# Token landing buffers per kind of expert block, scores per 64-row half, a 64-row tile on two array halves, and modulation weights in two loads

**Profiler page.** One profiled execution on the slowest core, in us unless ns is written; L12 is line 12 of the kernel. 1 busy time (PEld: TensorE's weight loads), 2 busy tenths in 40 slices (PEclk: granted clock), 3 DMA queues, 4 the chain that ended last, 5 costly groups with the idle time before them and its releaser, 6 DMA issues.

```text
span 1754.8 us, 31381 instructions
## 1 busy us (share of the span) xinstructions
PE 1290.4 (74%) x12095; PEld 705.4 (40%) x12095; DVE 733.4 (42%) x1371; ACT 430.8 (25%) x998; POOL 466.4 (27%) x470
## 2 busy tenths in 40 slices
PE   3998988689548987884279698876973888778710
PEld 1444444334425554452145344443452554344400
DVE  1499436533422221121939962553434221112146
ACT  1322234400113222232122223441010222222210
POOL 0245211227211111112416431111640111111144
PEclk9899989889579999997679899996965999999865
DMA  9674210320467789879725521014034886984941
GB/s 340 240 290 166 88 69 13 105 96 39 159 261 300 276 353 407 315 272 399 266 98 192 191 82 69 18 36 165 35 146 168 331 331 240 408 325 138 371 160 54
DMA packets 114231, 351.50 MB, mean 200 GB/s; under 512 B 8814, under 2 KB 9240, under 8 KB 114126
## 3 DMA queue, kind: packets, MB, share of 16 engines
q1 hardware_dynamic: 95294, 290.80, 43.6%
q0 software_dynamic: 14272, 46.85, 7.4%
q10 hardware_dynamic: 4560, 12.46, 2.1%
HBM read 320.80 MB, written 29.28 MB: 200 GB/s over the span
## 4 chain that ended last, share of the span: by engine, by line
PE 49%; DVE 25%; DMA 13%; issue 4%; ACT 4%; POOL 2%; SPq 1%; DVEq 1%; POOLq 0%; ACTq 0%
PE pair L1640 15%; PE pair L1451 9%; PE pair L1589 8%; PE pair L1651 6%; DMA reg_m<-h_scratch,slot_now 5%; DVE reg_m L1025 4%; DVE ring L1025 4%; PE pair L1432 2%; PE pair L1548 2%; DVE reg_m L1347 2%; PE pair L1540 1%; DVE reg_m L1350 1%; DMA ring<-in_w_down 1%; DVE ring L1067 1%; DMA reg_w<-in_w_down 1%
## 5 line engine op out<-in xcount | busy, mean ns | idle before, releaser
L1640 PE MATMUL pair<-ring,reg_m 128*32 128x256 f32 x4672 | 275.8, 395 | 67.7 <-DVE reg_m L1315 46.1
L1640 PEld LDWEIGHTS pair<-ring,reg_m 128*32 128x32 f32 x4672 | 158.4, 114 | 181.6 <-issue 95.4
L1320 DVE TENSOR_TENSOR reg_m<-reg_m,pair 128x128 f32<-128x128 f32 x95 | 27.3, 287 | 402.7 <-ACT reg_m L874 402.7
L882 ACT ACTIVATE reg_m<-pair 32x256 f32<-32x256 f32 x380 | 142.9, 376 | 178.8 <-PE pair L1651 117.4
L1451 PE MATMUL pair<-ring,reg_w 128*128 128x512 f32 (+1 forms) x352 | 157.5, 603 | 22.9 <-DVE ring L995 22.9
L666 POOL COPY slot_now<-slot_token 128x1 int32 (+1 forms) x66 | 12.3, 186 | 540.3 <-DVE reg_m L1315 429.1
L1651 PE MATMUL pair<-ring,reg_m 128*32 128x256 f32 x2336 | 134.5, 380 | 17.3 <-DVE reg_m L1324 17.3
L1589 PE MATMUL pair<-ring,reg_m 128*128 128x512 f32 (+1 forms) x320 | 142.0, 605 | 0.0
L1432 PE MATMUL pair<-reg_w,ring 128*128 128x512 f32 x256 | 118.0, 615 | 2.9 <-issue 2.9
L564 POOL TENSOR_TENSOR ring<-ring 128x606 f32<-128x606 f32 x64 | 112.7, 1761 | 14.7 <-ACT ring L739 9.9
L670 POOL DMA_INDIRECT reg_m<-h_scratch,slot_now x95 | 91.8, 966 | 62.6 <-POOL slot_now L666 52.5
(11 more groups left out here) (301 smaller groups left out, 1684.7 us busy)
## 6 DMA issues: line engine op xcount, KB each, us to landing
ring<-in_w_gate SPq DMA_DIRECT2D x18, 2048.0 KB, 9.7
ring<-in_w_up SPq DMA_DIRECT2D x18, 2048.0 KB, 13.2
ring<-in_w_down SPq DMA_DIRECT2D x18, 2048.0 KB, 11.5
ring<-in_w_ada SPq DMA_DIRECT2D x14, 2048.0 KB, 12.8
reg_w<-in_w_gate SPq DMA_DIRECT2D x14, 2048.0 KB, 11.3
reg_w<-in_w_up SPq DMA_DIRECT2D x14, 2048.0 KB, 11.7
reg_w<-in_w_down SPq DMA_DIRECT2D x14, 2048.0 KB, 11.3
reg_w<-in_w_ada SPq DMA_DIRECT2D x10, 2048.0 KB, 18.0
```

The source lines that it names most:

```text
L882: ins = A(y_row[b][:, q * Q:(q + 1) * Q], bank(2 + b)[q * TILE:(q + 1) * TILE, 0:Q], ACT.Copy)
L1640: ins = mm(bank(b)[q * TILE:(q + 1) * TILE, 0:2 * P].rearrange("p (s c) -> p s c", s=2), tok_t[b][:, k, :], both[:, :, c:c + P], start=(k ...
```

**Timings so far.**

| | us |
|---|---|
| median of three runs | 1747.47 (1746.56 to 1754.83) |
| the profiled execution | 1756.51 |
| its span | 1754.8 |
| PE busy | 1290.4 (74%) |
| DVE busy | 733.4 (42%) |
| POOL busy | 466.4 (27%) |
| ACT busy | 430.8 (25%) |

**Computes.**

```
mod = silu(c) @ w_ada + b_ada            # shift, scale, gate, twice
h = x * (1 + sc_a) + sh_a
q, k, v, u = split(h @ w_in)             # 512 + 512 + 512 + 1024 columns
q, k = partial_rope(q), partial_rope(k)
a = softmax(q1 k1) - lam * softmax(q2 k2)  # two maps a head, chunk mask for the prompt
o = rms_norm(a @ v) ; cv = silu(layer_norm(conv31(glu(u))))
x = layer_norm(alpha * x + g_a * (concat(o, cv) @ w_out))
h = x * (1 + sc_f) + sh_f
x = layer_norm(alpha * x + g_f * moe(h)) # 16 experts of 1024 -> 512 -> 1024, 2 a token
```

**Patch.**

- Landing: four buffers, one for s-even, one for s-odd, two for r-blocks; semaphores gathered and turned for each kind; a gather waits for the last transposition of its own kind alone and GpSimd no longer waits for its data. DVE waits for its transposition and then counts turned. PE reads the table ahead, inside the loop of the s-blocks.
- Scores: the matmul takes 64 rows of q_t and of the keys for each map; q_pad, its semaphore and GpSimd's copies are gone. GpSimd then only stores v.
- Tile 4: q, k and v are projected as two halves of 256 columns into partitions 0 to 63 and 64 to 127, the output projection as two halves of 512 columns likewise; ACT and DVE read them in two pieces.
- x is turned into banks 0 to 5 in turn (XT_BANK), the wait for the columns stands ahead of the third tile.
- Layer 0's first four loads of w_ada come in two parts each; the first half of the first modulation waits for the first parts only. The loads of w_in's columns 3 and 4 change places.

Unshown are renamed arguments, declarations, and in DVE's and ACT's reads of x the bank number (XT_BANK[t], XT_BANK[t] + 1); ACT's evictions at L777 and L846 call leave_rows.

```diff
@@ -53,6 +53,7 @@
...
+XT_BANK = [0, 2, 4, 0, 2]
@@ -153,7 +153,8 @@
...
-        landing = [reg_m[:, 1536 + b * Q:1536 + (b + 1) * Q] for b in range(2)]
+        landing = [reg_m[:, at:at + Q] for at in (1536, 1536 + Q, 4352, 4352 + Q)]
+        landing_of = {"s0": (0,), "s1": (1,), "r": (2, 3)}
@@ -343,7 +344,8 @@
...
-        gathered = sem("gathered")
+        gathered = {c: sem(f"gathered_{c}") for c in landing_of}
+        turned = {c: sem(f"turned_{c}") for c in landing_of}
@@ -421,7 +430,11 @@
...
-                        load_ada(0, n)
+                        sp.dma_start(by_k(ADA_SLOTS[0][n])[:, 0:4, :],
+                                     a["w_ada"][0].rearrange("(k p) c -> p k c", p=P)[:, 0:4, n * 512:(n + 1) * 512]).then_inc(ada_first, LANDED)
+                    for n in range(4):
+                        load(ADA_SLOTS[0][n], by_k(ADA_SLOTS[0][n])[:, 4:KD, :],
+                             a["w_ada"][0].rearrange("(k p) c -> p k c", p=P)[:, 4:KD, n * 512:(n + 1) * 512])
@@ -429,8 +442,8 @@
...
+                    load_in(l, 1, 4)
                     load_in(l, 0, 3)
-                    load_in(l, 1, 4)
@@ -595,32 +609,14 @@
...
-                seq(pool.memset(q_pad[:, :, :, :], 0.0))
-
-                def pad_q(i):
-                    t, h, b = i // 4, i % 4, i % 4
-                    r = ROWS[t]
-                    pool.wait_ge(qk_t_done, qt_per * l + t + 1)
-                    if i >= 4:
-                        pool.wait_ge(score_mm, at_per * l + i - 3)
-                    for m in range(2):
-                        half = slice(HD * m, HD * m + HD)
-                        ins = pool.tensor_copy(q_pad[half, b, m, 0:r], q_t[half, h, COL[t]:COL[t] + r])
-                    ins.then_inc(q_padded, 1)
...
-                for i in range(4, at_per):
-                    pad_q(i)
-                    if i % 4 == 2 and i > 4:
-                        store_v(i // 4)
-                    if i == 4:
-                        store_v(0)
+                for t in range(TILES):
+                    store_v(t)
@@ -659,29 +655,27 @@
...
-                def gather(buffers, at):
-                    i, n = base + at, len(buffers)
-                    pool.wait_ge(tok_done, i + 1)
+                def gather(c, turn, at):
+                    i, buffers = base + at, landing_of[c]
+                    n, first = len(buffers), buffers[0]
+                    pool.wait_ge(turned[c], turn + 1)
                     pool.sem_inc(pool_held, 1)
-                    pool.tensor_copy(slot_now[:, 0:n], slot_token[:, bass.ds(at, n)]).then_inc(index_now, n)
+                    pool.tensor_copy(slot_now[:, first:first + n], slot_token[:, bass.ds(at, n)]).then_inc(index_now, n)
                     pool.wait_ge(index_now, i + n)
                     pool.sem_inc(pool_held, 1)
-                    for j, b in enumerate(buffers):
+                    for b in buffers:
                         pool.indirect_dma_start(landing[b], None, h_quarters,
-                                                bass.IndirectOffsetOnAxis(slot_now[:, j:j + 1], 0)).then_inc(gathered, LANDED)
-                    pool.wait_ge(gathered, (i + n) * LANDED)
-                    pool.sem_inc(pool_held, 1)
+                                                bass.IndirectOffsetOnAxis(slot_now[:, b:b + 1], 0)).then_inc(gathered[c], LANDED)
...
+                    c = kind_of(k)
                     with pool.Fori(0, n_tiles) as g:
-                        if kind == "s":
-                            gather((n % 2,), start + g)
-                        else:
-                            gather((0, 1), start + g * 2)
+                        gather(c, turns[c] + g, start + g * len(landing_of[c]))
+                    turns[c] = turns_after(pool, turns[c], n_tiles)
@@ -763,6 +757,13 @@
...
+                def leave_rows(out, src, t):
+                    if t < 4:
+                        return A(out, src, ACT.Copy)
+                    for hf in range(2):
+                        ins = A(out[:, hf * 2 * P:(hf + 1) * 2 * P], src[hf * DEC:(hf + 1) * DEC, 0:2 * P], ACT.Copy)
+                    return ins
@@ -1113,8 +1117,14 @@
...
+                    if t < 4:
+                        ins = V.tensor_tensor(row.rearrange("p (n c) -> p n c", n=2), pair[b][:, :, :],
+                                              gate_bc[:, s, :].rearrange("p (n c) -> p n c", n=2), ALU.mult)
+                    else:
+                        for n in range(2):
+                            half, c = slice(n * DEC, (n + 1) * DEC), slice(n * 512, (n + 1) * 512)
+                            ins = V.tensor_tensor(row[:, c], pair[b][half, 0, :], gate_bc[half, s, c], ALU.mult)
+                    ins.then_inc(mix_read, 1)
@@ -1307,12 +1317,14 @@
...
-                def turn_tokens(buffers, at):
-                    i = base + at
-                    dve.wait_ge(gathered, (i + len(buffers)) * LANDED)
+                def turn_tokens(c, turn, at):
+                    i, buffers = base + at, landing_of[c]
+                    dve.wait_ge(gathered[c], (turn + 1) * (len(buffers) * LANDED))
                     dve.wait_ge(up_mm, i + 1)
                     for b in buffers:
-                        V.transpose(tok_t[b], landing[b].rearrange("p (j k) -> p k j", k=KD)).then_inc(tok_done, 1)
+                        V.transpose(tok_t[b % 2], landing[b].rearrange("p (j k) -> p k j", k=KD)).then_inc(tok_done, 1)
+                    dve.wait_ge(tok_done, i + len(buffers) + 1)
+                    dve.sem_inc(turned[c], 1)
@@ -1377,9 +1391,15 @@
...
-                for s in s4:
-                    weights(s)
+                if l == 0 and n == 0:
+                    pe.wait_ge(ada_first, 4 * LANDED)
+                else:
+                    for s in s4:
+                        weights(s)
                 for k in range(KD):
+                    if l == 0 and n == 0 and k == 4:
+                        for s in s4:
+                            weights(s)
                     for j in range(4):
                         ins = mm(bank(ADA_BANK[n])[32 * j:32 * j + 32, :], c_t[:, k, :], by_k(s4[j])[:, k, :],
@@ -1411,13 +1431,13 @@
...
                     for hf in range(2):
-                        if hf == 0 and t == 0:
+                        if hf == 0 and t == 2:
                             pe.wait_ge(cols_ready, l + 1)
-                        if t:
-                            pe.wait_ge((ht_dve, ht_act)[hf], TILES * l + t)
+                        if t > 2:
+                            pe.wait_ge((ht_dve, ht_act)[hf], TILES * l + t - 2)
                         for k in range(4):
                             c0 = (4 * hf + k) * P
-                            ins = tr(bank(4 + hf)[:, k * P:k * P + r], x[0:r, t, c0:c0 + P], ident[0:r, 0:r])
+                            ins = tr(bank(XT_BANK[t] + hf)[:, k * P:k * P + r], x[0:r, t, c0:c0 + P], ident[0:r, 0:r])
                         ins.then_inc(xt_mm, 1)
@@ -1439,6 +1459,14 @@
...
+                def project_rows(out, t, k, s):
+                    rows, flags = h_t[:, k, COL[t]:COL[t] + ROWS[t]], dict(start=(k == 0), stop=(k == KD - 1))
+                    if t < 4:
+                        return mm(out, rows, by_k(s)[:, k, :], **flags)
+                    for hf in range(2):
+                        ins = mm(out[hf * DEC:(hf + 1) * DEC, 0:2 * P], rows, by_k(s)[:, k, hf * 2 * P:(hf + 1) * 2 * P], **flags)
+                    return ins
@@ -1505,9 +1532,9 @@
...
                         pe.wait_ge(exp_done, at_per * l + i - 1)
-                    pe.wait_ge(q_padded, at_per * l + i + 1)
                     for m in range(2):
-                        ins = mm(pair[b][0:r, m, 0:keys], q_pad[:, i % 4, m, 0:r], kt[:, h, 0:keys], start=True, stop=True)
+                        half = slice(HD * m, HD * m + HD)
+                        ins = mm(pair[b][0:r, m, 0:keys], q_t[half, h, COL[t]:COL[t] + r], kt[half, h, 0:keys], start=True, stop=True)
                     ins.then_inc(score_mm, 1)
@@ -1584,10 +1610,16 @@
...
-                        for n in range(2):
+                        if t < 4:
+                            for n in range(2):
+                                for k in range(KD):
+                                    ins = mm(pair[b][:, n, :], mix_t[:, k, MCOL[t]:MCOL[t] + r], by_k(1 + n)[:, k, :],
+                                             start=(k == 0), stop=(k == KD - 1))
+                        else:
                             for k in range(KD):
-                                ins = mm(pair[b][0:r, n, :], mix_t[:, k, MCOL[t]:MCOL[t] + r], by_k(1 + n)[:, k, :],
-                                         start=(k == 0), stop=(k == KD - 1))
+                                for n in range(2):
+                                    ins = mm(pair[b][n * DEC:(n + 1) * DEC, 0, :], mix_t[:, k, MCOL[t]:MCOL[t] + r], by_k(1 + n)[:, k, :],
+                                             start=(k == 0), stop=(k == KD - 1))
```

(8 more changed lines are left out.)

38 lines of the change are left out of this document (21 added, 17 removed).

**Effect.** Change in run time: -3.2%.

The kernel after takes **1693.4 us** (median of 4 runs, 1690.2 to 1696.1) where the kernel before took 1748.5 beside it: a ratio of 0.968, with a 95% interval of 0.965 to 0.971, 55 us less. The forecast was 1684 with a range of 1667 to 1704. The forecast for the profiled execution was 1692.8, and the profiled execution of after took 1695.4 (span 1693.7): by the pair of traces 61.1 us are gone, by the medians 55.1. That difference of 6 us turns out to be part of the story.

A forecast was written before the change was run, and what follows sets the result against it. No engine bounds throughout: PE bounds projections, three engines alternate in attention, PE and DMA are near bounds in experts. Savings 26.9 + 12.7 + 11.6 + 6.6 + 4.7 + 1.2 = 63.7 off the 1747.5 median gave 1684 us, range 1667 to 1704.

The forecast's parts named there:

- Part 1: Expert stretch: landing buffers per kind of block let r-block gathers start earlier; 26.9 us saved, bounds 10 and 36.
- Rival A: Expert stretch: waits for weights take the place of waits for gathers, landing buffers give only 10 us; 1701 us, chance 0.11.
- The reads moved behind the ups: Expert single tiles: PE's table reads hide in its 1.15 us wait; 0.45 us back per s-even head, 0.3 between single tiles.
- Part 2: q and k projections of the 64-row tile: two column halves run at once; 12.7 us saved, bounds 0 and 13.8.
- the rule on row groups: Skill page: weight loads overlap matmuls only in differing row groups; would cost 1.7 us a tile, rejected from the trace.
- Part 3: Last tile's output projection and LayerNorm: column halves bring GpSimd's start forward to its previous store; 11.6 us saved, bounds 0 and 13.8.
- Part 4: Attention: scores in two simultaneous row halves and the last tile's v projection, less changes of array form; 6.6 us saved.
- One of the prediction's own signs of being wrong: Attention: PE's granted clock well under 0.88 would show the prediction wrong.
- Rival B: Attention: row halves don't overlap and every step changes form, giving -11.2 or about -5 us; 1696 us, chance 0.11.
- The 6.89 us: Attention: DVE's loss beside GpSimd's addition to the scale was said to stay, so no saving was counted.
- Part 5: Turning x through four more banks at layer starts: 4.7 us saved in layer 1, 1.2 in layer 0.
- Part 6: Layer 0's first modulation in two loads and two loads swapped: nothing saved; up to 1.6 us lost if x comes later.

The follow-up runs named there:

- experiment 1: Kernel before with only the landing buffers and counters per kind of block, TensorE's table reads left at the block heads: 1728.2 us, ratio 0.988.
- experiment 9: Kernel after, unchanged, measured again: 1694.1 us, ratio 0.970.
- Experiments 5 and 6: Kernel before and kernel after, each with half the expert weight loads in layer 1 (wrong results): layer 1's expert stretch 318.7 and 302.7 us.
- experiment 2: Kernel before with only the score matmuls per 64-row half and no padded queries: 1747.2 us, ratio 0.998.
- experiment 3: Kernel before with one wait more, holding GpSimd's addition to the scale until VectorE has combined the last head: 1742.6 us, ratio 0.996.

**Why the prediction was right, and where it was not.**

The range held, and the centre was 9 us too low by the medians. The total is made of terms that erred in both directions, so part of its nearness is luck.

- **Part 1, landing buffers** (26.9 predicted; 16 by the pair of traces, 18.8 by the means of all traces, 20.8 by experiment 1). The mechanism is as told: but for the block behind the reload of buffer A, the r-blocks start within 0.7 us and run in 7.1. The term that was mis-sized is what the weights leave. The middle of layer 0 went as summed (17.4 before the last expert, against 15.8), but the last expert's w_down was put at no loss beyond its own 1.08 us of waiting; it took 4.8 us back, as a longer wait and as up products at the lower clock level (6.55 us for 3.66, granted clock 0.56 from 770.2 to 777). The second half of that is not in every execution: experiment 9 has the wait and ups of 3.66. In layer 1 the wait at the same place went from 1.57 us to 6.11, and to 4.02 in experiment 9. Experiments 5 and 6 show that it was the loads. Rival A had the mechanism and the places, and its size, 10, was too pessimistic.
- **The reads moved behind the ups** (counted in part 1 as 0.45 a head, hidden). They don't hide: the wait there grew from 1.15 us to between 1.4 and 1.8 in most even tiles and between 1.2 and 1.6 in odd ones. What the move is worth in total is within the noise. The adds of the turn counter, put at 0.1 us, are of that order: VectorE's idle time ahead of a block's first transposition was 1.36 to 1.43 us in most rows before and is mostly 1.4 to 1.7 in experiment 1.
- **Part 2** (12.7): 6.7 and 5.6 by the traces. Right, and with it the reading that column halves work at once and the rejection of the rule on row groups: 32 matmuls of 256 columns in 3.67 us, where half of 7.08 is 3.54.
- **Part 3** (11.6): 8.1 by the traces (the predicted difference, 443.79 - 437.9, is 5.9 and not 5.8, which changes nothing). GpSimd's finish of tile 3 as the next limit was right, its moment was not. The step that failed is "DVE works 5.7 us": that work was moved up beside GpSimd's passes, and there the residual step takes 2.94 us instead of 1.22.
- **Part 4** (6.6): 1.8 by experiment 2, with whatever that edit did to the collision in it. The score matmuls are shorter as told: the halves overlap, and four of 512 keys take 1.13 us instead of 1.88. But many steps are held by projections or by the other engines, and the clock was lower, which is seen beside the losses and not shown to cause them. One of the prediction's own signs of being wrong did appear: between the same events of layer 0's attention the granted clock is 0.82 (247.02 to 363.87 had 0.85 before), and over the score steps 0.88 against 0.96. Rival B (-11.2 or -5) had the small size and not the reason.
- **The 6.89 us** beside GpSimd's addition: "stays, since that addition follows the last score by a DMA and moves with it". This is the step that was wrong outright, and the gain of 13.3 us by the pair of traces is why the sum came out so near. The addition waits for four broadcast loads that stand behind four others in one queue, and the eight took 14.7 us from the first issue in the one trace and 16.3 in the other (333.24 to 347.89, 324.68 to 340.95), and the collision depends on tenths of a microsecond.
- **Taking the saving off the median unchanged.** The profiled execution of before lay 9 us above its median (8 above the one measured beside after) and I had a row for the reason, the two stalls, without joining the two. With the 6.4 us of experiment 3 for a mean execution instead of 13.3, the traces' 61.1 become 54, and the medians say 55.
- **Part 5** (4.7 and 1.2): 5.6 and 1.0. **Part 6** (0): nothing to be seen apart.

By mean executions the sum reads 20.8 + 12.3 + 8.1 + 1.8 + 6.6 = 49.6 us; the remaining 5.5 are about what the kernel before loses to the collision on average (6.4), less what the kernel after still does. This is bookkeeping and no proof: experiment 1's interval alone is 8.6 us wide.

**What to carry to other kernels.**

A stall of one instruction beside another engine's is a matter of phase: before counting it as fixed, or as gone, ask how both come to their moment, and order them by a wait if the order costs nothing (one line, 6.4 us here). When the profiled execution lies above the median, look for such a stall first. And where two bounds are near, add up gains only as far as the next transfer that is waited for: 17.4 us of freed time became 12.6 at the last expert's weights.
